# Moving and adding unread TensorE products in the first units of the soft attention

## What was changed

It puts four instead of three unread products of 256 columns at the end of the projections, and lists the unread products of 128 columns by unit: 43 per layer over units 0 to 18, where there were 24 over units 0 to 15. Unit 0 keeps 3, unit 1 has 6 instead of 3, units 2 and 3 have 4 instead of 2, units 8 and 9 have 4 instead of 3, units 10 and 11 have 3 instead of 2, and units 16, 17 and 18 have 3, 3 and 2 instead of none. The others keep one or none.

```diff
-                keep_busy(nc, T, pe, psR[:, (last - 1) % 2], 3, 256)
+                keep_busy(nc, T, pe, psR[:, (last - 1) % 2], 4, 256)
...
-    FILL = (3, 2, 1, 0)
+    FILL = (3, 6, 4, 4, 1, 1, 0, 0, 4, 4, 3, 3, 1, 1, 0, 0, 3, 3, 2)
...
-                    if g < G0:
-                        keep_busy(nc, T, pe, psC, FILL[u // 2], P)
+                    if g < len(FILL):
+                        keep_busy(nc, T, pe, psC, FILL[g], P)
```

## The computation

```python
for l in range(2):                                   # two layers, x is 512 x 1024
    x = x + 0.5 * g0 * swiglu(norm(x), ...)
    z = h @ w_in                                     # projections of the token mix
    y_b = diff_attention(dq, dk, dv)                 # 4 heads, causal, two softmaxes each
    y_c = nsa(nq, ...)                               # 8 heads: compressed, selected and window keys
    x = x + g1 * concat([y_a, y_b, y_c]) @ w_out
    x = x + 0.5 * g2 * swiglu(norm(x), ...)
# a second block with another mix, and an expert layer that gathers rows, follow
```

## The kernel as it stood

| | us |
|---|---|
| median of three runs | 3922.31 (3915.27 to 3924.23) |
| profiled execution | 3925.97 |
| its span | 3924.2 |
| TensorE busy | 3515.8 (90%) |
| VectorE busy | 2179.0 (56%) |
| ScalarE busy | 1217.5 (31%) |
| GpSimd busy | 1614.9 (41%) |
| attention of the first layer, first scores | 584.20 |
| attention of the second layer, first scores | 1707.98 |

### One profiled run, no edit

The page is one execution under the profiler, slowest core; times in us unless marked ns, Lnnn a source line. Parts: engine busy times, 40 slices in busy tenths (PEclk is TensorE's granted clock), DMA queues, the critical chain, the costliest instruction groups (busy, mean ns, idle before and its releaser), DMA issues. The chain is left out here.

```text
span 3924.2 us, 41525 instructions
## 1 busy us (share of the span) xinstructions
PE 3515.8 (90%) x13806; PEld 2374.8 (61%) x13806; DVE 2179.0 (56%) x4271; ACT 1217.5 (31%) x2225; POOL 1614.9 (41%) x960
## 2 busy tenths in 40 slices
PE   6999999899999999998999999897877778777777
PEld 4888675678878887765788876663333333333333
DVE  6546356443326545456333356478777677667664
ACT  3332225443223333145333233332222222222221
POOL 3446330234454555310444642344544544444442
PEclk9999998999999999989999999999898998999998
DMA  6526220122444445200222521269999999999996
GB/s 241 193 103 256 106 89 1 44 86 96 152 144 170 154 178 204 91 22 1 84 96 97 193 92 43 70 252 386 421 421 421 421 422 421 421 421 422 421 420 277
DMA packets 141433, 839.55 MB, mean 214 GB/s; under 512 B 15824, under 2 KB 16464, under 8 KB 63952
## 3 DMA queue, kind: packets, MB, share of 16 engines
q0 software_dynamic: 73728, 536.90, 33.1%
q1 hardware_dynamic: 67536, 300.56, 21.1%
HBM read 835.31 MB, written 2.10 MB: 213 GB/s over the span
## 5 line engine op out<-in xcount | busy, mean ns | idle before, releaser
L256 POOL TENSOR_TENSOR wlo<-wraw,whi 128x1024 fp32r<-128x1024 f32 x357 | 909.2, 2552 | 1504.1 <-ACT whi L252 1503.8
L252 ACT ACTIVATE whi<-wraw 128x1024 fp32r<-128x1024 f32 x357 | 377.4, 1058 | 677.8 <-DMA wraw<-in_wts 385.2
L263 PE MATMUL f_ps<-f_hh,whi 128*128 128x512 f32 x1408 | 551.2, 391 | 0.0
L264 PE MATMUL f_ps<-f_hl,whi 128*128 128x512 f32 x1408 | 548.4, 389 | 0.0
L265 PE MATMUL f_ps<-f_hh,wlo 128*128 128x512 f32 x1408 | 548.2, 389 | 0.0
L1967 PE MATMUL g_psF<-g_low,g_diagb 128*128 128x512 f32 x660 | 330.9, 655 | 99.4 <-ACT g_diagb L2025 99.3
L1967 PE MATMUL g_psF<-g_own,g_diagb 128*128 128x512 f32 x576 | 279.5, 635 | 72.0 <-ACT g_diagb L2025 72.0
L521 DVE TENSOR_TENSOR f_a<-f_sg,f_ps 128x512 f32<-128x512 f32 x88 | 60.5, 688 | 501.7 <-PE f_ps L265 484.3
L1967 PE MATMUL g_psF<-g_top,g_diagb 128*128 128x512 f32 x524 | 261.0, 649 | 71.0 <-ACT g_diagb L2025 70.9
L1967 PEld LDWEIGHTS g_psF<-g_low,g_diagb 128*128 128x128 f32 x660 | 135.8, 210 | 289.6 <-issue 289.5
L2019 ACT ACTIVATE g_dotb<-g_dotb 128x4 f32<-128x4 f32 (+1 forms) x134 | 27.5, 205 | 898.9 <-DVE g_dotb L2109 890.1
(11 more groups left out here) (400 smaller groups left out, 6438.3 us busy)
## 6 DMA issues: line engine op xcount, KB each, us to landing
wraw<-in_wts SPq DMA_DIRECT2D x360, 512.0 KB, 3.3
m_wrow<-in_ada SPq DMA_DIRECT2D x52, 1024.0 KB, 6.3
m_erow<-in_ada SPq DMA_DIRECT2D x28, 1024.0 KB, 5.2
p_wt<-in_wtok SPq DMA_DIRECT2D x2, 3168.0 KB, 10.4
p_wt<-in_w SPq DMA_DIRECT2D x2, 3072.0 KB, 9.7
g_low<-in_uv,idx POOLq DMA_INDIRECT x165
g_own<-in_uv,idx POOLq DMA_INDIRECT x144, 24.4
g_top<-in_uv,idx POOLq DMA_INDIRECT x131, 24.9
```

Source lines behind the costliest of these rows:

```text
L252: self.nc.scalar.activation(self.T.whi[:, j % 4], self.T.wraw[:, j % 2], ACT.Copy).then_inc(self.M["w_hi"], 1)
L256: self.nc.gpsimd.tensor_tensor(self.T.wlo[:, j % 4], self.T.wraw[:, j % 2], self.T.whi[:, j % 4].bitcast(F32), ALU.subtract).then_inc(self ...
L263: self.nc.tensor.matmul(out, hi, xh, start=first, stop=False)
L264: self.nc.tensor.matmul(out, hi, xl, start=False, stop=False)
```

## Expected

TensorE was taken to set the pace at the start of each layer's attention. Per layer 8.4 + 1.5 - 5.2 = 4.7 us gained, 9.4 for two, gave 3913 us, range 3901 to 3928.

## On the chip

Run time stayed within half a per cent, down by 0.22%.

The kernel takes 3912.62 us (median of 21 runs, 3905.19 to 3917.62), before 3922.31 us (21 runs, 3910.42 to 3926.61). The ratio is 0.9978, 95% interval 0.9971 to 0.9985: 9.7 us faster, a small gain but clear of the noise. The profiled execution took 3916.55 us, its span 3914.8.

A forecast was written before the change was run, and what follows sets the result against it.

The forecast's parts named there:

- An early rise of the clock behind a dense run in unit 1: Each layer's attention: six products in unit 1 raise the clock in unit 1 or 2, worth up to 8.4 us per layer.
- Both layers alike: Start of attention: the clock falls after the idle stretch in each layer, so 4.7 us gained per layer is 9.4 for two.
- The price of the added products: End of projections and units 1 to 18: the added unread products cost 5.2 us per layer, half a microsecond at the projections.
- The gain behind unit 16: Units 16 to 18: avoiding the clock's fall behind the wait gives perhaps 1.5 us per layer; products there cost about 1.
- The strongest way to the other side: Attention: no earlier clock rise, all added products at the lower level on TensorE, about 3933 us; slower was given 0.20.

## Looking back

### Why the total came out as predicted, and which steps did not

**The main cause.** Unit 1's three extra unread products, in each layer, are the cause. (A unit is the part of the attention that scores one tile of query rows; there are 48 per layer, and the first 16, units 0 to 15, are the differential attention.) Alone they took the kernel from 3919.64 to 3906.9 us (ratio 0.9972, 0.9960 to 0.9984), and the whole change without them took 3921.44 us against 3919.72 (1.0010, 0.9996 to 1.0024), no faster. They do not keep the clock from falling; they make a fall cheap. Behind the idle 2.65 us between the projections and the attention, TensorE's granted clock fell to 0.50, 1.2 GHz, in 11 of the 16 layers profiled. Each time it fell 0.4 to 1.9 us after the first scores; with six products in unit 1 their run began 1.9 us after them, when the clock had fallen already. With three products in units 0 and 1 each it then stayed there until units 8 or 9, in all eight such layers of the profiles taken. With nine products in the two units it was back at 1.00 in unit 2 in all three layers where it fell. What a fall costs is read from kernels in which it came in one layer and not in the other, with the same instructions, as the time of units 0 to 15:

| kernel | clock fell | did not | price |
|---|---|---|---|
| three products in unit 1, a fourth product ahead of the attention | 41.93 | 30.99 | 10.94 |
| the whole change without unit 1's extra products | 43.52 | 32.33 | 11.19 |
| the whole change | 34.58 | 33.00 | 1.58 |
| unit 1's extra products alone | 33.25 | 31.66 | 1.59 |
| the three extra products in unit 0 instead | 33.16 | 31.65 | 1.51 |

**An early rise of the clock behind a dense run in unit 1** was the step that carried the prediction (3913 us, of which 8.4 us per layer come from it), and it held: where the clock falls, it is back 5 us after the first scores instead of 25 or more. The 8.4 us were nearly met by two terms that were off: in the first layer, with unit 1's products alone, units 2 to 7 gave 7.74 us (18.66 to 10.92), forecast 6.4, and units 8 and 9 gave 0.56 us (5.92 to 5.36), forecast 2, together 8.30. The same units of the second tile, from which the 6.4 was read, take 12.22 us at the higher level and are no measure for the first tile. The Trainium skill, page "TensorE: Matmul & The Clock Gate", section "What's actually happening", says that the throttled state is the default and that activity releases it. The trace agrees in that behind six products in 2.88 us the clock came up in the first layer; but in layers with three products in unit 1 TensorE read as busy for 20.00 of 20 us while the clock stayed at 0.50.

**"Both layers alike" failed.** The prediction took a fall in each layer as given, since both layers of the kernel before showed one. In the profiled execution after, only the first layer fell; the second ran at 1.00 from its first scores, and gave 8.90 us over units 0 to 15 where the first gave 5.76. In each of five kernels one layer fell and the other did not, with the same instructions. The same section of that page of the Trainium skill says that the monitor's window runs freely and does not reset with the kernel, so that the moment of a change depends on where the work lands in it; the pairs of layers above agree with that, 30.99 against 41.93 us from the same instructions, but no run here shifts the moment alone. The sum per layer is therefore an average over falls: 10.9 us of price become 1.6 us, and where no fall comes the change only costs, 33.00 us against 30.99. An estimate from these rows: if the clock falls in 8 of 10 layers, as it did with three products in units 0 and 1 each, and as often after the change, two layers gain about 10 us (per layer 0.8 x 7.35, less 0.2 x 2.01, less 0.43).

**The price of the added products was set too high.** Forecast 5.2 us per layer, of which 3.7 us for units 0 to 15. Where no fall came, units 0 to 15 took 2.01 us more than without the added products (33.00 against 30.99). After a fall the parts come to 2.58 us: unit 1's three products cost 1.21 us (3.39 us for unit 1 with them alone, 2.18 before), forecast 1.6; those of units 2 and 3 cost 0.92 us (4.07 against 3.15 us with unit 1's alone), forecast 1.1; those of units 8 to 11 cost 0.45 us (units 8 to 15 took 18.03 against 17.58 us with unit 1's alone), forecast about 1. The extra product of the projections cost 0.43 us, forecast half a microsecond.

**The gain behind unit 16 came out about as its two terms together.** The prediction counted 1.5 us per layer for a fall avoided there, less 1 us of products, so half a microsecond. The traces show a net 0.80 and 0.30 us for units 16 to 18. Over the longer stretch from unit 16 to the output projection nothing of it is left that can be told: six layers with these products took 115.15 to 118.40 us, mean 115.9, and ten without them 114.60 to 117.47 us, mean 116.0. With the additions of units 8 to 18 alone the kernel took 3917.33 us, 0.9995 of before (0.9981 to 1.0008), no difference that can be told. In sum, all that the change adds beyond unit 1 gives nothing that these runs can tell from zero.

**What the sum left out.** The second layer's attention from unit 19 on took 107.07 us before and 110.45 us after, 3.38 us given back at a mean granted clock of 0.91 instead of 0.94. The first layer lost nothing there (107.20 and 107.19). With unit 1's products alone this stretch took 106.43 and 105.91 us in the two layers. The added products are not the price of it by themselves: from unit 16 to the output projection the five other layers with the same products there (the first layer of this kernel, both of the one without unit 1's extra products, both of the one with the additions of units 8 to 18 alone) took 115.15 to 115.94 us, this one 118.40. What brought the later falls of this layer stays open. That the total, 9.7 us, meets the forecast 9.4 so closely is thus partly luck: the price was set too high, and in the profiled executions a larger gain in one layer paid for a loss that was not in the sum.

**The strongest way to the other side**, no earlier rise and every added product at the lower level, was priced at 3933 us. That sum takes the four products of units 2 and 3 at 1.1 us, as at the higher level; at 0.53 us each they come to 2.1 us per layer, and the price to 3935 us. The kernel with everything but unit 1's products shows that way without the run that brings the clock up: 3921.44 us, since the clock does not fall in every layer, and where it does not the products cost little.

### What to carry to other kernels

Where TensorE sets the pace and the granted clock reads 0.5 for long stretches, look for the idle stretch ahead of the fall, and put a dense run of unread products close behind it: here three more products, 1.2 us of work, brought the clock back 5 us after the first scores instead of 25 to 29. Four more products one and two units later, two in each unit, gained nothing (1.0011 of before, 1.0000 to 1.0022). Judge such a change by several profiles or by parts run alone, for two layers with the same instructions can differ by 11 us through the clock.

### What was not expected of the hardware

The clock's fall behind the same idle stretch of 2.65 us came in some layers and not in others: 11 of 16, with 30.99 and 41.93 us for units 0 to 15 from the same instructions. At the lower level four products in each of units 2 and 3 (2.02 us each time) did not bring the clock up, while six in one run of 2.88 us did, or six of 1.97 us in unit 0, in which the fall came, followed by three of 1.59 us in unit 1. The length of a run of unread products is not the whole of it: in the kernel before, the first layer's clock came up in unit 8, behind three such products (1.59 us) and the transposes after them (1.06 us). What tells these cases apart stays open.
